# Splitting the next expert's matrices in one block of its predecessor instead of two

**Profile.** The page is one execution under the profiler, slowest core; times in us unless marked ns, Lnnn a source line. Parts: engine busy times, 40 slices in busy tenths (PEclk is TensorE's granted clock), DMA queues, the critical chain, the costliest instruction groups (busy, mean ns, idle before and its releaser), DMA issues. The chain is left out here.

```text
span 3336.2 us, 60483 instructions
## 1 busy us (share of the span) xinstructions
PE 3007.2 (90%) x17420; PEld 2166.7 (65%) x17421; DVE 2076.8 (62%) x3375; ACT 1052.6 (32%) x1718; POOL 1064.1 (32%) x1351
## 2 busy tenths in 40 slices
PE   6988999899989998919999999999999999999980
PEld 3337544754475447518888877777777888888770
DVE  1276668765876686653465565566666666566647
ACT  0113222221222122212344443434444444344421
POOL 2002040204020401042344444444445444444443
PEclk8999999999999998959999999999999999999995
DMA  8530321032103210125677787788888888787865
GB/s 297 183 113 2 120 76 38 2 120 76 38 3 120 76 38 2 64 85 164 153 227 213 202 253 228 209 225 253 254 244 254 251 228 245 205 253 219 259 138 214
DMA packets 111487, 529.54 MB, mean 159 GB/s; under 512 B 15316, under 2 KB 15444, under 8 KB 90762
## 3 DMA queue, kind: packets, MB, share of 16 engines
q1 hardware_dynamic: 53116, 334.53, 27.0%
q0 software_dynamic: 55888, 188.58, 24.7%
q10 hardware_dynamic: 2368, 4.81, 0.4%
HBM read 408.19 MB, written 119.69 MB: 158 GB/s over the span
## 5 line engine op out<-in xcount | busy, mean ns | idle before, releaser
L532 PE MATMUL bank<-arena 128*128 128x512 f32 x1344 | 588.7, 595 | 8.6 <-DVE arena L1013 8.6
L1567 PE MATMUL bank<-w_high,xt_high 128*128 (+1 forms) x1416 | 569.7, 402 | 23.4 <-DVE xt_low L1775 19.4
L1567 PE MATMUL bank<-w_high,xt_low 128*128 (+1 forms) x1416 | 557.9, 394 | 0.0
L1567 PE MATMUL bank<-w_low,xt_high 128*128 (+1 forms) x1416 | 556.2, 393 | 0.0
L532 PEld LDWEIGHTS bank<-arena 128*128 128x128 f32 x1344 | 252.8, 191 | 324.2 <-issue 311.5
L1813 DVE SCALAR_TENSOR_TENSOR yo<-bank,list_w,g2p 128x512 f32<-128x512 f32 x320 | 225.5, 747 | 320.0 <-POOLq L1902 255.2
L1757 DVE TENSOR_TENSOR w_low<-raw,w_high (+1 forms) x260 | 305.8, 1221 | 79.1 <-ACT w_high L1638 67.5
L1887 POOL DMA_INDIRECT y_acc<-yo,sidx x176 | 298.8, 1698 | 87.7 <-POOL sidx L1885 85.9
L1567 PEld LDWEIGHTS bank<-w_high,xt_high 128*128 128x128 f32 x1416 | 269.0, 190 | 83.2 <-issue 31.5
L1638 ACT ACTIVATE w_high<-raw (+1 forms) x260 | 260.2, 1052 | 198.9 <-issue 127.0
L1585 PE MATMUL bank<-w_high,ht_high 128*128 (+1 forms) x704 | 290.7, 413 | 20.9 <-DVE w_low L1767 18.2
(11 more groups left out here) (417 smaller groups left out, 4613.2 us busy)
## 6 DMA issues: line engine op xcount, KB each, us to landing
raw<-in_w SPq DMA_DIRECT2D x65, 2048.0 KB, 11.3
raw<-in_w SPq DMA_DIRECT2D x65, 1024.0 KB, 7.3
arena<-in_w_in SPq DMA_DIRECT2D x28, 1536.0 KB, 11.5
wout<-in_w_mod SPq DMA_DIRECT2D x8, 2048.0 KB, 9.5
arena<-in_w_mod SPq DMA_DIRECT2D x4, 2048.0 KB, 14.4
arena<-in_xt SPq DMA_DIRECT2D x4, 2048.0 KB, 12.4
factors<-in_x SPq DMA_DIRECT2D x16, 512.0 KB, 13.3
u_rows<-tmp SPq DMA_DIRECT2D x16, 512.0 KB, 2.6
```

The lines of the kernel that those rows point to most:

```text
L532: mm = pe.matmul(bank[n % 4][:, :], wb[g % 2][:, c, (n % GRP) * P:(n % GRP + 1) * P], ut[:, c, :], start=(c == 0), stop=(c == DC - 1))
L1567: mm = pe.matmul(bank[2 + q][:, :], xt_p[q][xp][:, k, :], w13p[wp][:, bass.ds(par * DC + k, 1), :].rearrange("p a n -> p (a n)"), start=(k ...
```

**Timings so far.**

| | us |
|---|---|
| median of 3 runs (3301.48 to 3334.28) | 3313.86 |
| the profiled execution's own time | 3338.05 |
| its span in the trace | 3336.2 |
| TensorE (PE) busy over the span | 3007.2 (90%) |
| VectorE (DVE) busy | 2076.8 (62%) |
| ScalarE (ACT) busy | 1052.6 (32%) |
| GpSimd (POOL) busy | 1064.1 (32%) |
| down products of 176 blocks, first to last start | 1518.9 to 3240.9, 9.8 a block |
| from 1900 to 2200 us: PE, DVE, ACT, POOL busy | 287.46, 182.03, 124.50, 141.17 |
| a 2 MB and a 1 MB weight load, issue to landing (median) | 11.3 and 7.3 |

**Reference program.**

```python
def _moe_ffn(u, w_router, e_bias, w13, w2, ws13, ws2):
...
    def body(acc, blk):
        tok, wt, e = blk
        xb = jnp.take(h_pad, tok, axis=0)
        gate, up = jnp.split(xb @ w13[e], 2, axis=-1)
        y = (jax.nn.silu(gate) * up) @ w2[e]
        return acc.at[tok].add(y.astype(jnp.float32) * wt[:, None]), None
...
    shared = (jax.nn.silu(sg) * su) @ ws2
    return (acc[:n].astype(u.dtype) + shared).reshape(bsz, s, d)
```

**Modification.** All four pieces of the next expert's w13 are split in the first block of its predecessor. Both pieces of w2 are split at the end of that same step. Before, two pieces of w13 were split in the first block and two in the second, and w2 at the end of the step after the second. The wait of ScalarE ahead of the w2 split is for y_ready at b + 1, one block later than before relative to the step, since the call now passes b and not b - 1. The table entry SPLIT_B is still computed and no longer read.

```diff
@@ ScalarE: next_turn, and the same in VectorE
-                    if b in (FIRST_SPLIT, FIRST_SPLIT + 1) and when == b - FIRST_SPLIT + SPLIT_A:
+                    if b == FIRST_SPLIT:
@@ ScalarE: step
-                next_turn(b, j, SPLIT_A, w13_loaded, h_ready, split13, HALVES[0])
-                next_turn(b, j, SPLIT_B, w13_loaded, h_ready, split13, HALVES[1])
+                next_turn(b, j, SPLIT_A, w13_loaded, h_ready, split13, range(PIECES))
                 gate(b, q)
                 copy_x(b + 2, q)
-                next_turn(b - 1, j - 1, SPLIT_B, w2_loaded, y_ready, split2)
+                next_turn(b, j, SPLIT_A, w2_loaded, y_ready, split2)
@@ VectorE: step
-                next_turn(b, j, SPLIT_A, split13, HALVES[0])
-                next_turn(b, j, SPLIT_B, split13, HALVES[1])
+                next_turn(b, j, SPLIT_A, split13, range(PIECES))
                 times_up(b, q)
                 copy_x(b + 2, q)
...
-                next_turn(b - 1, j - 1, SPLIT_B, split2)
+                next_turn(b, j, SPLIT_A, split2)
```

**Effect.** The edit cost 1.6% of the run time.

The changed kernel took 3378.27 us (median of 4 runs, 3375.3 to 3378.83), the kernel before 3323.81 us in the runs beside it: a ratio of 1.0158, 95% interval 1.011 to 1.0206. On a second chip it was 3380.45 against 3327.77 us, 1.0174 (1.013 to 1.0219). So the change costs 53 to 54 us.

A forecast was written before the change was run, and what follows sets the result against it. The loop of TensorE and GpSimd's scatter was taken to set the pace. Some 8 us of TensorE's waits back, less 2 or 3 us of new waits for hm, gave 3314 - 6 = 3308 us, range 3286 to 3332 us.

The forecast's parts named there:

- no change within 1%: Whole kernel: the time stays within 1% of the kernel before, chance 0.77.
- no work is added: Expert stage: two pieces of w13 move to the first block and the w2 split one block forward, no work added or removed.
- neither VectorE nor ScalarE is full on average: Expert stage: VectorE waits 255.2 us for output buffers, so neither VectorE's total work nor ScalarE's sets the pace.
- the w2 split would no longer hold up the down product: TensorE's 18.2 us of waits charged to VectorE's w2 split: about a third of these and of hm's 8.1 us back, some 8 us.
- a tie: VectorE, first block after a two-block expert: old start 4.7 us, new start 4.6 us, with ht_low 2.3 us earlier.
- 2 or 3 us of new waits for hm: TensorE in first blocks: new waits for the product hm, taken off the gain of some 8 us.
- the loop of GpSimd's scatter is left alone: Expert stage: the loop of TensorE and of GpSimd's scatter sets the pace, and the change leaves both alone.
- The way named as the strongest to slower: VectorE's first block holds 10.5 us; not made up, about 0.7 us on some 62 experts makes 43 us, 3357 us.
- all of slower: Whole kernel: slower by over 1%, chance 0.10.

**Why the prediction was wrong.**

The forecast was 3308 us, no change within 1%; the kernel took 3378.27 us, slower by 1.6%.

The main cause: TensorE now waits behind VectorE for hm, the product that it must turn at the end of each step, since VectorE has all four pieces of w13 (4.63 us) ahead of it in an expert's first block. From the start of the step's output (yo) to hm VectorE needed 7.2 us in such a step; the fullest steps that were common before (w2 and two pieces) needed 6.2 us, and none of 49 had a wait for hm, against 20 of 53 after. These waits rose from 8.1 to 35.0 us, and after most of the longer ones TensorE's clock was at half for 3.4 or 6.8 us: 51.2 us against 10.2. Putting hm, with the low part of the turned rows behind it, between the second and the third piece on VectorE alone took the waits for hm to 3.0 us and the low clock to 10.2 us, and the ratio to the kernel before from 1.016 or 1.017 to 1.0066. The four pieces hurt as much as they do because VectorE often comes to them late, out of a wait for the output buffer: 2.0 us late on average after the change, and as much before it. With all splits left as changed and the 1 MB load held to its old place (the 2 MB load, which SyncE starts behind it, moved too), VectorE came 0.6 us late, hm waits fell from 40.8 to 17.6 us, and the ratio from 1.0174 to 1.0078. With both loads held by waits of their own the ratio was 1.0108. So hm moved between the pieces gives back about 60% of the loss, later loads 40 to 55%; both at once were not tried. The parts of the change alone cost 0.79% (four pieces, w2 in its old place) and 0.25% (w2 alone), together 1.6 to 1.7%.

Point by point:

- That no work is added, and that neither VectorE nor ScalarE is full on average: right (2076.8 and 2077.3 us busy on VectorE), and of no help. What counts is how much stands ahead of the one result that TensorE needs in that block.
- That the w2 split would no longer hold up the down product: right, and undersized. About a third of its 18.2 us of waits was booked as gain; they fell by 14.1 us.
- That the start of a first block would be "a tie", w2 plus two pieces (4.7 us) against four pieces (4.6 us), with 2 or 3 us of new waits for hm: this is the step that failed. The waits for hm grew by 26.9 us. The tie added up the splits alone. From the start of yo to hm the four pieces take 7.2 us and not the 6.2 us of w2 and two pieces, since VectorE stands still 0.81 us ahead of them (probably the read of the turn table and the branch, which ran unseen behind the w2 split before; no run took it away). The working also took the old start from the wrong block: w2 and two pieces stood in an expert's second block (in the kernel before, the 2 MB load, which waits for the last two pieces, starts at 2396.39 us, right behind the two pieces that VectorE began at 2393.23 us, after w2), so a first block between experts of two blocks went from two pieces to four.
- That the loop of GpSimd's scatter is left alone: wrong. Splitting earlier frees the raw buffers earlier and swaps the two loads. VectorE's wait for the output buffer grew from 255.2 to 323.0 us, and the spread of the scatters' intervals from 2.1 to 3.0 us (2.1 us again with the loads held).
- The clock was in no term of the sum. It made some 20.5 of the 36.1 us that the profile accounts for.
- The way named as the strongest to slower, a VectorE that cannot make up its 10.5 us in the first block when GpSimd is late, with 3357 us, was near the mechanism that came. It was priced as waits alone, without the clock, 21 us too low, and all of slower was given one chance in ten.

Still open: why these load times, or this order, make the scatters uneven; how much the 1.0066 that stays with hm between the pieces owes to that; and what the 0.81 us ahead of the four pieces costs by itself.

**What to carry to other kernels.**

When work is packed into one step of a software pipeline, add up on each engine what stands ahead of the result that the busiest engine waits for, starting from the latest moment the trace shows that engine to begin, and not its mean load. Count the gaps between its instructions too: two rows of splits of the same length, 4.7 and 4.6 us, took 6.2 and 7.2 us here with what stood around them. Put the urgent result between the deferrable pieces: it took two lines here and brought the waits for hm from 35.0 to 3.0 us, though the next result in line then waited (ht_low, from 2.0 to 25.2 us) and the kernel stayed 0.7% slower than before the change. And where a finished buffer releases the next load, moving the work moves the transfer too: look at what other transfer will then be in flight.
